# Selections, gathers and dots of the first half's tokens placed among the second half's front stages

### What is the reference?

```python
def one_block(xb):
    q = (xb @ lp['peer_wq']).reshape(PEER_BLOCK, PEER_HEADS, 2, PEER_HALF)
    s1 = jnp.einsum('bhd,kd->bhk', q[:, :, 0], lp['peer_sub_keys'][0])
    s2 = jnp.einsum('bhd,kd->bhk', q[:, :, 1], lp['peer_sub_keys'][1])
    v1, i1 = lax.top_k(s1, PEER_TOPK)
    v2, i2 = lax.top_k(s2, PEER_TOPK)
    cand = (v1[..., :, None] + v2[..., None, :]).reshape(PEER_BLOCK, PEER_HEADS, PEER_TOPK * PEER_TOPK)
    sc, ci = lax.top_k(cand, PEER_TOPK)
    e1 = jnp.take_along_axis(i1, ci // PEER_TOPK, axis=-1)
    e2 = jnp.take_along_axis(i2, ci % PEER_TOPK, axis=-1)
    idx = (e1 * N_KEYS + e2).reshape(PEER_BLOCK, PEER_HEADS * PEER_TOPK)
    gate = jax.nn.softmax(sc, axis=-1).reshape(PEER_BLOCK, PEER_HEADS * PEER_TOPK)
    u = lp['peer_u'][idx]
    act = jax.nn.gelu(jnp.einsum('bkd,bd->bk', u, xb), approximate=False)
    return jnp.einsum('bk,bkd->bd', gate * act, lp['peer_v'][idx])
```

### Which lines change?

The feed's plan starts with the second half's front. `cuts` names 96 places in its stages, each with a gap (time that passes first) and a room (time for added work); `plan_beside` fills the rooms in order, and at each place every engine runs its part of that list. Gathers of v are not issued there. The up stage's plan goes on where this one stops. The sparse tiles come earlier in the list of selections, the tile of weights has two slots, a selection has 25 steps in place of 15, and what other engines do for a step (exp, gelu, transposes) is laid some time behind it. The hooks in the stages are alike; a few are shown.

```diff
+            env["feed"] = Feed(BESIDE_INTERVAL)
             env["select"] = Select(nc, sb, pb, sems, rest, consts, sparse, env["keys"], env["qt"], env["keys_loaded"], env["q_loaded"])
+            beats = plan_beside(env["feed"])
+            env["select"].count([e for beat in beats.values() for e in beat])
+            env["beside"] = Beside(env["select"], io, beats)
...
+                if not part.ns:
+                    pe.wait_ge(keys_loaded, 16)
+                beside.tensor(pe, "start")
...
+                    if use in beside_at:
+                        beside.tensor(pe, *beside_at[use])
...
+                    for l in range(NL):
+                        beside.pool(pool, "grow", n, l)
...
                     V.tensor_tensor(part, part, inv_ps[:] if l < NL - 1 else inv_ps[:, 1], ALU.subtract).then_inc(inv_grown, 1)
+                    beside.vector(dve, "grow", n, l)
...
                 V.tensor_tensor(whole[:, n % 2], half[:, n % 2, 0], half[:, n % 2, 1], ALU.add).then_inc(joined, 1)
+                beside.vector(dve, "merge", n)
...
-        self.weight = sb(ph, "pick_weight", [P, P])
+        self.weight = sb(ph, "pick_weight", [P, 2, P])
...
-        if i:
-            act.wait_ge(self.w_turned, i)
-        self.nc.scalar.activation(self.weight[:], self.dots[:, i % 2], ACT.Gelu).then_inc(self.gelu_done, 1)
+        if i >= 2:
+            act.wait_ge(self.w_turned, i - 1)
+        self.nc.scalar.activation(self.weight[:, i % 2], self.dots[:, i % 2], ACT.Gelu).then_inc(self.gelu_done, 1)
...
-    [("S", 0), ("S", 1), ("S", 2), ("D", 0), ("S", 3), ("D", 1), ("D", 2), ("S", 4), ("D", 3)])]
+    [("S", 0), ("S", 1), ("S", 2), ("S", 3), ("D", 0), ("S", 4), ("D", 1), ("D", 2), ("D", 3)])]
...
-STEPS = 15
-FETCH_STEP, READ_STEP = 1, 4
+STEP_COST = (1.7, 1.7, 2.6, 2.6, 2.6, 2.6, 1.7, 1.7, 2.5, 2.9, 1.3, 1.7, 2.2, 2.2, 1.7, 2.3, 1.7, 1.6) + 6 * (2.35,) + (0.4,)
+STEPS = len(STEP_COST)
+FETCH_STEP, FINISH_STEP, READ_STEP, GROUP_STEP = 2, 3, 5, 6
...
+BESIDE_INTERVAL, UP_INTERVAL, DOWN_INTERVAL = 1.7, 2.3, 1.6
...
+            v_ok = v_ok and self.values
...
+def cuts():
+
+
+
+    out = [(("start",), 0.0, 9.0)]
+    out += [(("in", n), 2.0, 5.3) for n in range(4)]
+    out += [(("square", p), 21.7 if p else 5.3, 4.4 if p else 5.5) for p in range(NP)]
+    out += [(("side", q), 0.0 if q > 2 else 12.6, 7.4) for q in range(2, SIDE)]
+    for n in range(NC):
+        out += [(("grow", n, 0), 6.7 if n else 22.0, 1.5), (("grow", n, 1), 3.0, 2.4), (("grow", n, 2), 0.8, 2.4),
+                (("grow", n, 3), 0.8, 2.4), (("grow", n, 4), 0.5, 1.7)]
+    out += [(("norm",), 20.0, 2.0), (("attend",), 27.0, 12.0)]
+    for b in range(NB):
+        out += [(("values", b), 5.9 if b else 13.5, 7.0 if b + 1 < NB else 12.0)]
+        out += [(("turned", b), 0.8, 6.0 if b + 2 < NB else 0.0)]
+    out += [(("merge", -1), 6.0, 6.0)]
+    out += [(("merge", n), 2.6, 4.2) for n in range(KD)]
+    out += [(("output", -1), 5.0, 6.0)]
+    out += [(("output", n), 0.9, 4.4) for n in range(KD - 1)]
+    return out
+
+
+def plan_beside(feed):
+
+
+    beats = {}
+    now = 0.0
+    first = [("rows", 0), ("scores", 0, 0), ("scores", 0, 1), ("query", 0, 1), ("scores", 0, 2), ("scores", 0, 3)]
+    for cut, gap, room in cuts():
+        out = beats[cut] = first
+        first = []
+        now += gap
+        end = now + room
+        if cut == ("start",):
+            now += 5.0
+        while True:
+            now += feed.flush(now, out)
+            feed.issue(now, out)
+            if now >= end:
+                break
+            cost = feed.dots(now, out)
+            if not cost and feed.main[0][0] != "wait":
+                e = feed.main[0]
+                waits = e[0] == "select" and e[1] + 1 < NSEL and e[2] >= FETCH_STEP and not SELECT[e[1] + 1].sparse
+                long = STEP_COST[e[2]] if e[0] == "select" else 1.6
+                if not waits and now + long <= end + 0.5:
+                    cost = feed.take(now, out)
+            now += cost or 0.25
+    feed.now = now + 45.0
+    return beats
...
+class Beside:
+    def __init__(self, select, io, beats):
+        self.select, self.io, self.beats = select, io, beats
+
+    def sync(self, sp, *cut):
+        for e in self.beats[cut] if self.beats else ():
+            self.select.on_sync(sp, self.io, e)
...
+    feed.interval, feed.values = UP_INTERVAL, True
+    PIECE, LOW = 1.8, 1.25
+    now = pe = feed.now
...
-        for j in range(NJ):
-            ins = V.max(out=self.best[0:n, j, 0:8], in_=self.s_in[0:n, j])
-        self.link(ins)
-        yield
+        for part in range(2):
+            carry(self.dve, self.carried)
+            for j in range(part * QJ * 2, (part + 1) * QJ * 2):
+                ins = V.max(out=self.best[0:n, j, 0:8], in_=self.s_in[0:n, j])
+            if part:
+                self.link(ins)
+            yield
```

More of the change, by code:

```diff
@@ L520, in rwkv_inputs @@
     place = {u: i for i, u in enumerate(uses)}
+    beside_at = {("in", n): ("in", n) for n in range(4)}
+    beside_at.update({("rate", p): ("square", p) for p in range(NP)})
+    beside_at.update({("side", q): ("side", q) for q in range(2, sides)})
     evicted = {}
@@ L573, in _ @@
                         store(n - COUNT - 4)
+                    if n < 7:
+                        beside.sync(sp, "in", n - 3)
+                    elif n <= COUNT + FIRST and n % 3 == 1:
+                        beside.sync(sp, "square", (n - 7) // 3)
+                    elif n >= COUNT + 5:
+                        beside.sync(sp, "side", n - COUNT - 3)
                 for q in range(sides - 4, sides):
                     store(q)
+                    if q + 1 < sides:
+                        beside.sync(sp, "side", q + 1)
                 for q in range(3):
@@ L627, in _ @@
                 S = nc.scalar
+                beside.scalar(act, "start")
                 for use in uses:
[L629 to L639, removed]
@@ L677, in _ @@
                             nc.gpsimd.memset(raw[s][q][:, 0:1], 0.0).then_inc(edges_ready, 1)
+                beside.pool(pool, "start")
+                for use in uses:
+                    if use in beside_at:
+                        beside.pool(pool, *beside_at[use])
             @block.vector
@@ L748, in _ @@
                     dve.sem_inc(turn_done, 1)
+                for q in range(2, sides):
+                    beside.vector(dve, "side", q)
 class Side:
@@ L1131, in _ @@
                 else:
+                    for n in range(NC):
+                        for l in range(NL):
+                            beside.sync(sp, "grow", n, l)
                     sp.wait_ge(state_ready, NC + 2)
@@ L1455, in _ @@
                         early.load(sp, io, m)
+                    beside.sync(sp, "attend")
+                    for b in range(NB):
+                        beside.sync(sp, "values", b)
+                        beside.sync(sp, "turned", b)
                     if not part.ns:
@@ L1470, in _ @@
                         nc.gpsimd.memset(vtok[:, 0], 0.0).then_inc(padded, 1)
+                    beside.pool(pool, "attend")
+                    for b in range(NB):
+                        beside.pool(pool, "values", b)
+                        beside.pool(pool, "turned", b)
                 @block.tensor
                 def _(pe):
+                    beside.tensor(pe, "attend")
                     kv_ready(pe)
@@ L1523, in _ @@
                             score(b + 1)
+                        beside.tensor(pe, "values", b)
                         values(b)
+                        beside.tensor(pe, "turned", b)
                 @block.scalar
@@ L1553, in _ @@
                     for b in range(NB):
+                        beside.scalar(act, "values", b)
                         values(b)
+                        beside.scalar(act, "turned", b)
                 @block.vector
@@ L1579, in divide @@
                         link(V.reciprocal(m[:, 5], m[:, 4]))
+                        beside.vector(dve, "values", b)
                         dve.wait_ge(o_summed, b + 1)
@@ L1727, in _ @@
                 early.load(sp, io, m)
+                beside.sync(sp, "merge", m - 2)
+            for m in range(KD - 2, KD):
+                beside.sync(sp, "merge", m)
+        @block.gpsimd
+        def _(pool):
+            for m in range(-1, KD):
+                beside.pool(pool, "merge", m)
         @block.tensor
         def _(pe):
+            beside.tensor(pe, "merge", -1)
             for n, (m, t) in enumerate(ORDER):
@@ L2146, in _ @@
             def _(sp):
-                for n in range(2, KD):
+                o.load(sp, 2)
+                beside.sync(sp, "output", -1)
+                for n in range(3, KD):
                     o.load(sp, n)
+                    beside.sync(sp, "output", n - 3)
+                beside.sync(sp, "output", KD - 3)
+                beside.sync(sp, "output", KD - 2)
                 for j in range(2):
@@ L2163, in _ @@
```

(200 more changed lines are left out.)

247 lines of the change are left out of this document (125 added, 122 removed).

### What does the profiler show before the change?

One profiled execution on the slowest core, in us unless ns is written; L12 is line 12 of the kernel. 1 busy time (PEld: TensorE's weight loads), 2 busy tenths in 40 slices (PEclk: granted clock), 3 DMA queues, 4 the chain that ended last, 5 costly groups with the idle time before them and its releaser, 6 DMA issues. The chain is left out here.

```text
span 4310.3 us, 58496 instructions
## 1 busy us (share of the span) xinstructions
PE 3585.2 (83%) x22315; PEld 2583.7 (60%) x22315; DVE 2382.9 (55%) x4939; ACT 1144.0 (27%) x2038; POOL 1420.4 (33%) x1252
## 2 busy tenths in 40 slices
PE   6999977888996678698888898988687777888996
PEld 4777736874336555576666666756454454555555
DVE  3622242212402322599998988897666666765445
ACT  3311122232201122322226253626211111111222
POOL 0011100220002101024445454444465666665540
PEclk8999975999998958899999999999888998998998
DMA  5111161232230013278889899989999999999992
GB/s 193 59 63 51 42 240 50 90 123 88 78 98 3 7 47 117 95 234 285 296 296 397 319 336 343 381 312 345 375 385 392 374 380 392 396 391 394 390 376 74
DMA packets 382581, 1002.78 MB, mean 233 GB/s; under 512 B 36609, under 2 KB 134857, under 8 KB 374624
## 3 DMA queue, kind: packets, MB, share of 16 engines
q0 software_dynamic: 150912, 549.52, 33.7%
q1 hardware_dynamic: 231392, 449.49, 29.9%
HBM read 892.33 MB, written 106.55 MB: 232 GB/s over the span
## 5 line engine op out<-in xcount | busy, mean ns | idle before, releaser
L2268 POOL DMA_INDIRECT u_rows<-in_u_rows,idx_u x512 | 639.4, 1249 | 917.0 <-DVE dots L2306 697.0
L2306 DVE CUSTOM_DVE_ANT_0 u_rows<-u_rows,x_rows 128x1024 f32<-128x1024 f32 x512 | 619.8, 1222 | 110.7 <-DMA u_rows<-in_u_rows,idx_u 87.6
L2279 POOL DMA_INDIRECT v_rows<-in_v,idx_v x512 | 592.4, 1157 | 260.7 <-issue 142.1
L3031 PE MATMUL hid_ps<-dh,u_high 128*128 128x512 f32 x1152 | 474.0, 411 | 59.1 <-DVE u_low L3114 39.3
L3031 PE MATMUL hid_ps<-dl,u_high 128*128 128x512 f32 x1152 | 471.7, 409 | 0.0
L3031 PE MATMUL hid_ps<-dh,u_low 128*128 128x512 f32 x1152 | 470.4, 408 | 0.0
L3309 ACT ACTIVATE dh<-v_raw 128x1024 fp32r<-128x1024 f32 x128 | 135.4, 1058 | 736.5 <-DMA v_raw<-in_v 575.9
L2365 PE MATMUL ff_ps<-v_rows,diag 128*8 128x512 f32 x2048 | 261.0, 630 | 60.4 <-DMA v_rows<-in_v,idx_v 58.8
L3364 PE MATMUL score_ps<-w_high,dh 128*128 128x512 f32 x384 | 173.2, 451 | 150.4 <-DVEq L3446 125.4
L3031 PEld LDWEIGHTS hid_ps<-dh,u_high 128*128 128x128 f32 x1152 | 225.1, 195 | 121.3 <-DVE u_low L3114 51.9
L607 PE MATMUL ps_b<-hb,w_b 128*128 128x512 f32 x576 | 257.8, 601 | 19.9 <-DMA w_b<-in_w_in 9.8
(11 more groups left out here) (584 smaller groups left out, 6657.4 us busy)
## 6 DMA issues: line engine op xcount, KB each, us to landing
u_raw<-in_u SPq DMA_DIRECT2D x128, 512.0 KB, 6.4
v_raw<-in_v SPq DMA_DIRECT2D x128, 512.0 KB, 12.2
hidden_saved<-hid SPq DMA_DIRECT2D x128, 256.0 KB, 6.2
gates_saved<-gates SPq DMA_DIRECT2D x32, 1024.0 KB, 8.0
hidden_back<-hidden_saved SPq DMA_DIRECT2D x128, 256.0 KB, 13.6
g_back<-gates_saved SPq DMA_DIRECT2D x64, 320.0 KB
slab_late<-in_w_ada SPq DMA_DIRECT2D x16, 1024.0 KB, 7.2
g_back<-gates_saved SPq DMA_DIRECT2D x32, 384.0 KB
```

The lines of the kernel that those rows point to most:

```text
L2268: self.nc.gpsimd.indirect_dma_start(self.u[:, n % RU], None, self.io["u_rows"], bass.IndirectOffsetOnAxis(ap=index, axis=axis)).then_inc(l ...
L2279: self.nc.gpsimd.indirect_dma_start(self.v[:, n % RV], None, self.io["v"], bass.IndirectOffsetOnAxis(ap=index, axis=0)).then_inc(self.v_la ...
L2306: V.tensor_tensor_reduce(self.u[:, n % RU], self.u[:, n % RU], self.xt[:], 1.0, 0.0, ALU.mult, ALU.add, accum_out=self.dots[:, i % 2, k:k ...
L3031: mm = nc.tensor.matmul(ps[b % 2][:], u[:, b % RING, k], h[:, k], start=at == 0, stop=at == 3 * KD - 1)
```

### How long did it take before?

| | |
|---|---|
| median of 3 runs | 4310.44 us (4301.59 to 4315.65) |
| profiled execution | 4312.07 us, span 4310.3 us |
| PE, DVE, ACT, POOL busy | 83%, 55%, 27%, 33% of the span |
| DMA moved | 1002.78 MB, mean 233 GB/s |
| gathers of u / of v | 512 / 512 on GpSimd, 639.4 / 592.4 us |
| chain that ended last, by engine | DMA 14%, PE 8%, DVE 4%, POOL 3% |

### What happened to the run time?

The edit saved 4.4% of the run time.

The changed kernel takes 4121.73 us (median of 4 runs, 4106.66 to 4130.11) against 4313.05 us before: ratio 0.9557, interval 0.9523 to 0.959. That is 191 us faster, 102 us short of the 4,020 forecast and inside the range.

The account below looks back on a forecast made before the run. The up stage was taken as bound by VectorE, later near TensorE's pace, the down stage by DMA. 4310 - 145 (up) - 210 (down) + 50 (front) is about 4,005, with waits 4,020 us; range 3,920 to 4,150.

Parts of the forecast that it names:

- the up stage: Stretch of hid products: about 5,000 TensorE products at 4.8 per us, 1,227 us now, taken as 1,080, 145 us saved.
- the down stage: Last stretch, bound by DMA: some 170 fewer gathers, about 90 MB, 230 us at 390 GB/s, taken as 210 us saved.
- the front: Second half's front: gets 50 us longer, from dots running over their rooms by up to 1.3 us and late landings.
- set aside for waits: Whole kernel: a little added for waits between five ordered queues, from about 4,005 to 4,020 us.
- What moved: Into the front, where VectorE and DMA are free: about 390 us of VectorE work and 180 gathers of 512 KB.
- allowance for TensorE's own limit: Down stage: 210 us saved taken in place of 230, as TensorE comes nearer to its own limit there.
- The forecast's reason: Front: dots run over a room's end by up to 1.3 us, some 75 rooms on VectorE's own chain; 50 us with late landings.
- The rival of the forecast: Front: in-order engines make nearly every room a wait, growth about 400 us, 4,355 us in all; slower given 0.05.

### Why was the prediction right in kind, and where its sum was off?

**The main cause.** The gain comes from DMA work that went out of the down stage, where DMA is the limit, into the front, where DMA stood nearly idle (share 0.01 in the scan before). At the first product of the down stage 374 gathers of 512 KB are left in place of 596, and the stage takes 196 us less. Three measurements carry this. With selections alone in the front, 592 gathers were left, and the kernel took 4291.2 us; with the gathers and dots there too it takes 4121.7. In the kernel before, halving the bytes of 224 gathers without taking out one instruction took 126 us off the time (4312.2 to 4185.8); their dots stayed, so this is not VectorE's relief. And over five kernels the stretch from the first product of the down stage to the end follows the gathers left, which are all that GpSimd runs there (the fifth column has their count). The lines give the stretch, its us, busy us (instructions) of TensorE, weight loads, VectorE, ScalarE and GpSimd, then granted clock, DMA share and GB/s, for the changed kernel, rooms in the front's input stage alone, nothing in the front, the kernel before, and selections alone in the front.

```profile
3054.60:4128.00 1073.40, 932.12 (x4292) 647.59 (x4290) 631.28 (x882) 234.46 (x298) 412.22 (x374) 0.95 0.86 314
2980.50:4196.00 1215.50, 997.75 (x4597) 660.06 (x4595) 722.35 (x1041) 238.27 (x303) 620.62 (x532) 0.92 0.93 347
3116.20:4348.00 1231.80, 1008.79 (x4661) 663.88 (x4659) 738.45 (x1069) 239.12 (x303) 649.99 (x560) 0.93 0.94 354
3047.90:4310.00 1262.10, 1029.11 (x4725) 671.77 (x4723) 759.16 (x1105) 241.04 (x304) 691.64 (x596) 0.91 0.96 361
3010.80:4287.00 1276.20, 1028.52 (x4725) 669.66 (x4723) 756.62 (x1101) 240.54 (x304) 685.68 (x592) 0.91 0.94 355
```

From 374 to 592 gathers that is 0.93 us for each, and the other kernels lie within 18 us of that line.

VectorE's relief from selections is the lesser part: moving them alone, against the same new plan with nothing in the front, gave 56 us (4347.0 to 4291.2). What the moved dots gave beside their gathers no run separates. The re-planning as such gave nothing: without moved work it cost 35 us (4312.2 to 4347.0).

Against the forecast the up stage gave 64 us less, the down stage 14 less, and the front cost 45 more; 15 had been set aside for waits, which leaves the 108 us between 4,020 and the profiled 4,128.

**What moved: right.** The forecast put about 390 us of VectorE work and 180 gathers into the front. VectorE's busy time there rose from 230 to 628 us, with 208 dots and 212 gathers of u.

**The up stage: mis-sized.** The forecast counted some 5,000 matrix products at 4.8 per us, 1,040 us, and took the stage from 1,227 to 1,080. It went from 1,233 to 1,151. The stage before had TensorE busy for 1,086 us of 1,233, so at that busy time no relief of VectorE could bring more than the idle 147. And the work did not stay the same: with u gathered ahead, v could be gathered and summed sooner, so its records on TensorE rose from 5,359 to 5,714, of which the sums of v (first column below) went from 608 to 1,056. Before and after:

```profile
1784.50:3017.50 1233.00, 72.32 (x608) 12.86 (x608) 0.00 (x0) 0.00 (x0) 180.70 (x158) 0.95 0.87 315
...
1879.20:3031.00 1151.80, 127.46 (x1056) 23.17 (x1056) 0.00 (x0) 0.00 (x0) 304.93 (x265) 0.99 0.93 341
```

TensorE is now busy for 1,096 of 1,152 us. The rate was no obstacle, 5.1 per us between 2400 and 2800 us; over the stage the granted clock was 0.99 of the full 2.4 GHz level where it had been 0.95. The error was in the count of the work: the same stage of the kernel before already held 5,359 records, 1,086 us of busy time.

**The down stage: size nearly right, by two errors.** The forecast had 170 gathers fewer and 210 us; 222 were fewer and gave 196 us. It multiplied bytes by the rate of full DMA, 1.34 us for each gather; at that price 222 gathers are 298 us, 102 more than were gained. Most of the difference has a place: the limit changed hands. The gathers run out at about 3,780 us, and the last 299 us before the closing norms are TensorE's, busy for 294 of them at a DMA share of 0.53. The forecast's allowance for TensorE's own limit, 20 us, was right in kind and too small, and the larger number of gathers made up for it: the near hit of this term is luck in part.

**The front: mis-sized.** 50 us were forecast, 95 measured. By first products of each stage the growth is 11 us before the inputs start, 25 in the inputs, 24 in the scan, 1 in the norm, 13 in the attention, 7 in the merge and 16 in the output, less 2 at the end. The forecast's reason was that work in rooms on VectorE's own chain runs over. It can hold for the scan's 24 us and for some 3 of the merge's 7: with rooms in the input stage alone VectorE's wait before the scan's 40 level subtractions stood at 90.5 us, against 42.4 with all rooms filled and 94.9 before, and the front grew by 22 us in all.

What the forecast left out is the input stage, where TensorE is the limit, not VectorE. The windows of that stage, before and after:

```profile
1005.00:1303.00 298.00, 274.71 (x641) 116.31 (x643) 79.28 (x133) 54.51 (x75) 1.76 (x5) 0.98 0.28 83
...
1016.00:1339.00 323.00, 289.47 (x745) 129.18 (x746) 254.14 (x768) 61.43 (x88) 77.85 (x65) 0.96 0.54 179
```

TensorE was busy for 275 of 298 us, and now computes 85 of the selections' score products besides: 15 us more of busy time and 10 more of idle, with waits of 12 us before those products, the longest, 5.5, for their queries. Another 32 score products stand ahead of the first input product, where the first 11 us are lost.

It also left out waits that are no overrun of a room. In the attention and the output, before and after:

```profile
PE wo_ps_b L1856 <- POOL wo_low_b L1846: 9.1, 1, 9.1
...
PE s_ps_b L1489 <- DVE att_s_b L1566: 2.5, 1, 2.5
...
DVE u_rows L2413 <- DMA x_rows<-h_rows: 17.1, 1, 17.1
...
PE wo_ps_b L1942 <- POOL wo_low_b L1932: 17.0, 4, 13.1
PE s_ps_b L1552 <- DVE att_s_b L1635: 16.7, 1, 16.7
```

At the change of tile one dot waits 17.1 us for the next tile's tokens, and in VectorE's order the attention's own work stands behind it, so that TensorE's scores wait 16.7 us in place of 2.5, 14 more, about the 13 by which the attention grew. In the output stage TensorE waits 17.0 us, in place of 9.1, for a split of weights on GpSimd, whose queue now has gathers in it; 13.1 of them fall before the stage's first product, where all 9.1 fell before: 4 us of the merge's growth, and only 4 of the 16 of the output stage itself. Eight of those 16 are TensorE's own: busy for 60.6 us in place of 52.7 with as many products, at a granted clock of 0.87 in place of 0.97. The rival of the forecast, a front longer by 400 us, did not come.

The 35 us that the new plan costs with nothing in the front were in no term either; whether the changed kernel pays them too is not shown.

The Trainium skill, "Perfetto Trace Analysis", section "Optimization Strategy", says of a kernel whose most-contended engine changes over time that "performance may be improved by interleaving those regimes". By that advice this kernel gains, and the runs agree: 4347.0 us with nothing interleaved into the front, 4121.7 with it.

The Trainium skill, "HBM Reference", section "Specifications (TRN2)", gives about 425 GB/s for a core that streams alone, bounded by its 16 DMA engines, and 358 as a core's share. The trace agrees that a lone core gets beyond that share, but, for this mix of loads and gathers, not with the size: 387 to 394 GB/s at a DMA share of 1.03 and 1.04; there the measurement decides.

### What carries over to other kernels?

Ask of work that can move not what it takes on its engine but which limit it lifts where it leaves: here dots and gathers were worth 170 us, mainly by the bytes that went with them (half-size rows, with every dot in place, gave 126), and selections, which took 145 us of VectorE there, 56. A room on a chain of many short steps is not free, but it may pay: the rooms from the scan on cost 73 us and gave 142. Read the busy time of the engine that takes over before you size the gain, and look at the end of the stage that was relieved: where the lifted limit runs out early, another engine sets the rest.

### What did the hardware show unexpectedly?

Taking bytes from a stage with full DMA saved less than their share of the bandwidth: 59 MB at 386 GB/s are 152 us, and 120 were saved. While the gathers of u ran with rows of 2 KB in place of 4 KB, DMA was as full (share 1.01 and 1.03) but moved 370 GB/s in place of 388; once they had ended, and nearly only v was gathered, both kernels moved the same, 391 and 389 GB/s. So the loss goes with the 2 KB rows: over that stretch the lower rate is worth 33 us (718 us at 370 GB/s would take 685 at 388). Why such rows move fewer bytes per us no run shows.

The second half's scan, with the same instructions, took 185 us at a mean granted clock of 1.00 (rooms in the input stage alone), 191 at 0.94 (the kernel before) and 196 at 0.90 (half-size rows). The changed kernel's scan had 0.90 too, so a few of its 24 us of growth may be the clock's.

In the run with nothing in the front, TensorE's mean granted clock was 1.00 of the 2.4 GHz level while it was busy for 200 of 200 us, and 0.73, between that level and 1.2 GHz, in a later stretch where it was busy for 97 of 200.
